# A Mamba-2 scan and a grouped attention: B-by-C products and turns of B moved within the chunk, maxima taken head by head, token weighting moved from VectorE to ScalarE

**Trace summary.** How to read it: one execution, slowest core, us unless ns; L and a number is a source line. 1 busy time by engine, 2 the same in 40 slices (tenths; PEclk the granted TensorE clock), 3 DMA queues, 4 the chain that set the end, 5 groups by cost and what they waited for, 6 DMA issues and landing times.

```text
span 2982.2 us, 47112 instructions
## 1 busy us (share of the span) xinstructions
PE 2865.0 (96%) x19366; PEld 2708.0 (91%) x19366; DVE 1765.5 (59%) x2612; ACT 1105.7 (37%) x1750; POOL 253.3 (8%) x197
## 2 busy tenths in 40 slices
PE   9999999997799999999999999999988899999997
PEld 5999999985589999999999999999844698999997
DVE  6567666646666655667564646467777738432334
ACT  5211226445865211146211126653333436211123
POOL 0000002000020000010000001000037611000002
PEclk9999999999999999999999999999999999999999
DMA  6445443420034444443443434522211133322233
GB/s 232 156 155 178 155 151 129 154 77 11 22 121 137 165 130 142 147 152 119 163 146 130 143 115 138 173 90 72 92 43 29 45 109 117 118 85 67 71 106 113
DMA packets 106967, 350.32 MB, mean 117 GB/s; under 512 B 11137, under 2 KB 29825, under 8 KB 106497
## 3 DMA queue, kind: packets, MB, share of 16 engines
q1 hardware_dynamic: 101122, 338.27, 34.4%
q10 hardware_dynamic: 5632, 9.05, 0.9%
HBM read 336.66 MB, written 10.62 MB: 116 GB/s over the span
## 4 chain that ended last, share of the span: by engine, by line
PE 86%; DVE 6%; ACT 3%; issue 3%; POOL 1%; DMA 0%; SPq 0%; ACTq 0%; DVEq 0%
PE P L1647 79%; PE P L1598 2%; ACT pb L865 1%; DVE st L1229 1%; PE P L1706 1%; PE P L1850 1%; PE P L1928 1%; POOL mraw L678 1%; DVE wl L1102 1%; PE P L1893 1%; POOL toff L682 0%; DVE xl L1142 0%; DVE toff L1429 0%; PE P L1966 0%; DVE ft L1134 0%
## 5 line engine op out<-in xcount | busy, mean ns | idle before, releaser
L1647 PE MATMUL P<-xh,wh 128*128 128x320 f32 x4016 | 1018.3, 313 | 7.1 <-DVE xl L1142 6.0
L1647 PE MATMUL P<-xl,wh 128*128 128x320 f32 x4016 | 1005.5, 309 | 0.0
L1647 PE MATMUL P<-xh,wl 128*128 128x320 f32 x4016 | 1005.1, 309 | 0.0
L751 ACT CAST wh<-raw 128x1024 fp32r<-128x1024 f32 (+1 forms) x431 | 482.2, 1120 | 964.2 <-PE P L1647 811.2
L1102 DVE TENSOR_TENSOR wl<-raw,wh 128x1024 fp32r<-128x1024 f32 (+1 forms) x431 | 565.9, 1313 | 292.1 <-ACT wh L751 292.0
L1647 PEld LDWEIGHTS P<-xh,wh 128*128 128x128 f32 x4016 | 696.0, 188 | 15.8 <-issue 6.9
L1647 PEld LDWEIGHTS P<-xl,wh 128*128 128x128 f32 x4016 | 695.7, 188 | 2.6 <-issue 0.2
L1647 PEld LDWEIGHTS P<-xh,wl 128*128 128x128 f32 x4016 | 695.9, 188 | 0.0
L1647 PE MATMUL P<-hh,wh 128*128 128x320 f32 x1408 | 382.3, 312 | 0.0
L1647 PE MATMUL P<-hl,wh 128*128 128x320 f32 x1408 | 377.1, 308 | 0.0
L1647 PE MATMUL P<-hh,wl 128*128 128x320 f32 x1408 | 376.9, 308 | 0.0
(11 more groups left out here) (238 smaller groups left out, 2443.0 us busy)
## 6 DMA issues: line engine op xcount, KB each, us to landing
raw<-wgu_d SPq DMA_DIRECT2D x216, 512.0 KB, 3.6
mraw<-wmod_d SPq DMA_DIRECT2D x128, 512.0 KB, 3.5
raw<-wdB_d SPq DMA_DIRECT2D x64, 704.0 KB, 4.0
raw<-wdA_d SPq DMA_DIRECT2D x32, 704.0 KB, 5.2
raw<-ain_d SPq DMA_DIRECT2D x28, 512.0 KB, 3.5
raw<-sz_d SPq DMA_DIRECT2D x26, 512.0 KB, 3.8
raw<-sx_d SPq DMA_DIRECT2D x24, 512.0 KB, 3.5
raw<-aout_d SPq DMA_DIRECT2D x16, 512.0 KB, 3.5
```

Source lines behind the costliest of these rows:

```text
L751: nc.scalar.copy(wh[:, u.u % SPLITS, 0:n], raw[:, u.u % 2, 0:n]).then_inc(hi_done, 1)
L1647: ins = nc.tensor.matmul(P[:, u.banks[i], 0:C], w[:, u.u % SPLITS, k * 128:(k + 1) * 128], m[:, k, C * h:C * h + C], start=(k == 0 and w i ...
```

**Timings so far.**

| what | value |
|---|---|
| median of 3 runs | 2984.36 us (2981.81 to 2991.09) |
| time of the profiled execution | 2983.99 us |
| its span in the profile | 2982.2 us |
| PE busy | 2865.0 us (96%) |
| DVE busy | 1765.5 us (59%) |
| ACT busy | 1105.7 us (37%) |
| POOL busy | 253.3 us (8%) |
| granted clock of TensorE, mean | 0.987 |

**Reference program.**

```python
def one_block(q_blk):                       # attention, 8 query heads, 2 key heads
    s = jnp.einsum('bqgrd,bkgd->bgrqk', q_blk, k) * scale
    p = jax.nn.softmax(s, axis=-1)
    return jnp.einsum('bgrqk,bkgd->bqgrd', p.astype(v.dtype), v)
...
cs = jnp.cumsum(dtc * a.reshape(G, E), axis=2)          # the scan
xdt = xc * dtc[..., None]
lmat = jnp.exp(jnp.where(tri, seg, -jnp.inf))
cb = jnp.einsum('bclgn,bcsgn->bclsg', cc, bc)           # products of B and C
y_diag = jnp.einsum('bclsge,bcsgep->bclgep', cb[..., None] * lmat, xdt)
decay_out = jnp.exp(cs[:, :, -1:] - cs)
chunk_states = jnp.einsum('bclgn,bclge,bclgep->bcgepn', bc, decay_out, xdt)
...
s_last, s_prev = lax.scan(step, s0, (chunk_states, chunk_decay))
y_off = jnp.einsum('bclgn,bcgepn,bclge->bclgep', cc, s_prev, jnp.exp(cs))
```

**Change tried.** Six edits, in two stages.

- In a global attention job VectorE takes the maximum of one head, negates and scales it, and then the other's; ScalarE waits for each head's own before that head's exponential. Other jobs are as before, with the count of the semaphore shifted by 16 (GLOBALS).
- In the scan, for the items of chunks 1, 2 and 3, ScalarE weights the tokens (`weighted`, eight activations with a scale per token, one per head of 64 columns), after the square of y of two items back and ahead of the second half's exponentials. VectorE keeps the weighting in the pre-pass and in chunk 0.
- TensorE forms the products of B and C for the next chunk after the second half of its segments and the state update, instead of ahead of its first segments. It turns B of a chunk one item later, between the part from the states and the second half of the segments, and ScalarE copies it out there, ahead of its weighting.

```diff
--- before.py
+++ after.py
@@ -153,6 +153,10 @@
 
 WIN = 128
 WINDOW = (0, 8, 24, 32)
+
+
+
+GLOBALS = 16
 
 
 def attention_jobs():
@@ -466,6 +470,10 @@
             b = 2 * (job.i % 2)
             return P[:, b:b + 2, 0:job.n]
 
+        def maxima(job, h):
+
+            return 2 * job.i + h + 1 if job.kind == "gl" else GLOBALS + job.i + 1
+
         def out_bank(job):
             return 7 if job.kind == "gl" else 6 + job.i % 2
 
@@ -858,10 +866,10 @@
 
             def exps(job):
                 i, q = job.i, job.i % 4
-                act.wait_ge(nm_done, i + 1)
                 if i >= 2:
                     act.wait_ge(tr_done, jobs[i - 2].g1)
                 for h in range(2):
+                    act.wait_ge(nm_done, maxima(job, h))
                     nc.scalar.activation(pb[:, i % 2, h, 0:job.n], score(job)[:, h, :], ACT.Exp, bias=st[:, 1, q, h:h + 1],
                                          scale=1.0 if job.kind[0] == "n" else HD ** -0.5,
                                          accum_out=st[:, 2, q, h:h + 1]).then_inc(p_done, 1)
@@ -966,6 +974,17 @@
                         act.wait_ge(em_add, 2 * i + hf)
                     A(eb, P[:, 1, :], ACT.Exp).then_inc(e_done, 1)
 
+                def weighted(i):
+
+                    j, g = ITEMS[i]
+                    n = STATES.index((j, g, 0))
+                    act.wait_ge(x_cp, i + 1)
+                    act.wait_ge(wdt_done, 1)
+                    act.wait_ge(s_sum, n - 1)
+                    for q in range(GH):
+                        ins = A(xw[:, n % 2, HD * q:HD * q + HD], xtok[:, i % 2, HD * q:HD * q + HD], ACT.Copy, scale=wdt[:, 0, j, GH * g + q:GH * g + q + 1])
+                    ins.then_inc(xw_done, 1)
+
                 def square_y(i):
                     j, g = ITEMS[i]
                     act.wait_ge(y_done, i + 1)
@@ -985,9 +1004,13 @@
                     if i >= 1:
                         square_y(i - 1)
                     if nxt < len(ITEMS):
+                        if i > 0 and ITEMS[i][1] == 0 and ITEMS[i][0] < BLK - 1:
+                            tokens_of(ITEMS[i][0])
+                        if 0 < ITEMS[nxt][0] < BLK - 1:
+                            weighted(nxt)
                         exps(nxt, 1)
-                        if ITEMS[nxt][1] == 0 and ITEMS[nxt][0] < BLK - 1:
-                            tokens_of(ITEMS[nxt][0])
+                        if nxt == 0:
+                            tokens_of(0)
 
                 def high_y(f):
                     act.wait_ge(y_done, GROUPS * (BLK - 1) + f // 4 + 1)
@@ -1226,9 +1249,16 @@
                     table = tb[job.t % 2].rearrange("p (h w c) -> p h w c", h=2, w=3)[:, :, w, :]
                     me(V.tensor_tensor(score(job)[:, :, 0:2 * WIN], score(job)[:, :, 0:2 * WIN], table, ALU.add))
                     me.wait()
+                factor = -1.0 if job.kind[0] == "n" else -HD ** -0.5
+                if job.kind == "gl":
+                    for h in range(2):
+                        me(V.reduce_max(mx[:, h:h + 1], score(job)[:, h, :], AXX))
+                        me.wait()
+                        V.tensor_scalar(nm[:, h:h + 1], mx[:, h:h + 1], factor, None, ALU.mult).then_inc(nm_done, 1)
+                    return
                 me(V.reduce_max(mx, score(job), AXX))
                 me.wait()
-                V.tensor_scalar(nm, mx, -1.0 if job.kind[0] == "n" else -HD ** -0.5, None, ALU.mult).then_inc(nm_done, 1)
+                V.tensor_scalar(nm, mx, factor, None, ALU.mult).then_inc(nm_done, 1)
 
             def shares(job):
                 i, q = job.i, job.i % 4
@@ -1432,7 +1462,7 @@
                                             ALU.mult).then_inc(offm_done, 1)
                         products(nxt, 0)
                         for n, x in enumerate(STATES):
-                            if n >= len(PREPASS) and x[0:2] == (j, g):
+                            if n >= len(PREPASS) and x[0:2] == (j, g) and j == 0:
                                 dve.wait_ge(x_cp, nxt + 1)
                                 weighted(n, xtok[:, nxt % 2, :])
                         products(nxt, 1)
@@ -1913,8 +1943,8 @@
                         else:
                             pe.wait_ge(x_cp, nxt)
                         turn_x(j, g, 2)
-                        if g == 0:
-                            products(j)
+                        if nxt == 0:
+                            products(0)
                         segments(nxt, 0)
                         if j:
                             if nxt == GROUPS:
@@ -1928,11 +1958,17 @@
                                 ins = mm(P[:, 4 + w, :], xs[:, XT + 4 + g, chunk(j)], (sf if w == 0 else sbw[:, j - 1, :])[:, 512 * g:512 * g + 512],
                                          start=True, stop=True)
                             ins.then_inc(off_done, 1)
+                        if i > 0 and ITEMS[i][1] == 0 and ITEMS[i][0] < BLK - 1:
+                            j = ITEMS[i][0]
+                            pe.wait_ge(s_done, len(PREPASS) + sum(1 for x in STATES[len(PREPASS):] if x[0] < j))
+                            turn_b(j, 7)
                         segments(nxt, 1)
                     if i >= 0:
                         j, g = ITEMS[i]
                         if j:
                             states_of(i)
+                        if nxt < len(ITEMS) and ITEMS[nxt][1] == 0:
+                            products(ITEMS[nxt][0])
                         pe.wait_ge(m_done, 2 * i + 2)
                         pe.wait_ge(x_cp, i + 1)
                         if i:
@@ -1947,10 +1983,9 @@
                                 for out, h in pair:
                                     ins = mm(out, toff[:, i % 2, 64 * h:64 * h + 64], ident, start=False, stop=True)
                         ins.then_inc(diag_done, 1)
-                    if nxt < len(ITEMS) and ITEMS[nxt][1] == 0 and ITEMS[nxt][0] < BLK - 1:
-                        j = ITEMS[nxt][0]
-                        pe.wait_ge(s_done, len(PREPASS) + sum(1 for x in STATES[len(PREPASS):] if x[0] < j))
-                        turn_b(j, 7)
+                    if nxt == 0:
+                        pe.wait_ge(s_done, len(PREPASS))
+                        turn_b(0, 7)
 
             def gated_totals():
```

**Estimate beforehand.** TensorE was taken to wait in both stages: for the attention's exponentials, and in the scan for VectorE's last product. 2984.4 - 10 (attention) - 14 (chunk changes) + 13 (ScalarE's weighting) = 2973.4 us, say 2973.5, range 2965 to 2983.

**Effect.** Run time stayed within half a per cent, down by 0.37%.

| | before | after |
|---|---|---|
| median | 2984.36 us | 2973.20 us |
| ratio of the runs | | 0.9963, 95% interval 0.9953 to 0.9973 |
| span of the profiled execution | 2982.2 us | 2970.8 us |
| DVE busy | 1765.5 us | 1752.8 us |
| ACT busy | 1105.7 us | 1128.3 us |

A forecast was written before the change was run, and what follows sets the result against it.

The forecast's parts named there:

- Attention, 0.67 us per job, 10 us in all: Global attention: first exponential starts after half the maximum, roughly 0.8 us, second half hidden; 0.67 us from each of 16 jobs.
- The change of chunk, 4.6 us at three changes, 14 us: Scan: B-by-C products behind the segments save TensorE's 3.09 us wait and 1.5 us of products, at three changes.
- ScalarE's weighting, 13 us of loss: Scan: eight weights ahead of ScalarE's exponential lengthen the loop by 1.1 us per item, 13 us over twelve items.
- the loop of the items: Scan: from VectorE's product over its evacuation to ScalarE's square and exponentials, GpSimd's add, back to the product; grows 1.1 us.
- 2.3 us of weights: Scan, ScalarE: eight weights of 64 columns, estimated at 0.29 us each, take 2.3 us per item.
- 0.8 us of slack: Scan: the exponential ends at 2288.27 and GpSimd starts its add at 2289.08, a slack taken off the weights' cost.
- 0.43 us by which GpSimd's add shortens: Scan: the add takes 1.29 us without VectorE beside it against 1.71 us, taken off the weights' cost.
- VectorE's own weighting wasn't limiting: Scan: the loop from VectorE's product back to it, not VectorE's weighting, was taken to set the pace; no size given.
- 1 us for the scan: Scan as a whole: 14 us gained at chunk changes against 13 us lost to weighting, about even, 1 us faster.

**Why the prediction was right in its total and in its direction, and where two of its terms were off.**

The kernel went from 2984.36 to 2973.20 us, ratio 0.9963 (0.9953 to 0.9973). 2973.5 us were forecast.

The main cause is the attention edit. With it alone, the scan left as it was, the kernel took 2974.36 us against 2983.20 us for the kernel before, measured beside it: 8.8 us. In the scan two effects of like size nearly cancel: with the moves of the products and turns added, the weighting still on VectorE, it took 2964.85 us, and the weighting on ScalarE, where the change puts it, brought it back to 2973.20 us. Each of the two is 4 to 5 us smaller than forecast, so the total within 0.3 us of the forecast is in part luck.

**Attention, 0.67 us per job, 10 us in all: right in sum, a little large per job.** The job's period fell by 0.54 us, from 4.92 to 4.38 us, 8.6 us over 16 jobs. The forecast let the first exponential start after half the maximum and hid the other half under it. The half maximum is 0.82 us as estimated, which gives the 0.67 us (1.49 - 0.82), but the second half isn't wholly hidden. In one job of the changed kernel, the second head's factor starts at 690.22 and its exponential only at 690.41, 0.86 us behind the first's at 689.55, where before they followed each other by 0.79 us. The first exponential starts 1.11 us behind the start of the maximum (689.55 - 688.44), where it took 1.73 us before (697.60 to 699.33): 0.62 us saved there, less 0.07 us, is the 0.54 us within rounding. The traces of before and after differ by 10.5 us in this stage. The other 1.9 us come with the clock: just behind the first job TensorE idled 3.58 us for ScalarE in the kernel before, and the granted clock was 0.71 in the stretch behind it, with the scores' matmuls of the next job at 2.08 us in place of 1.13:

```profile
674.50:682.80 8.30, 6.17 (x28) 3.87 (x30) 4.02 (x8) 2.90 (x7) 0.00 (x0) 0.71 0.01 3
```

The changed kernel, after an idle time of 3.04 us, had 1.00 in the same stretch:

```profile
674.00:679.60 5.60, 3.81 (x28) 2.54 (x28) 4.06 (x9) 3.01 (x7) 0.00 (x0) 1.00 0.02 4
```

(Columns: stretch, busy us of PE, PEld, DVE, ACT and POOL, granted clock, DMA share, GB/s.) 1.00 is the level of 2.4 GHz, and a mean of 0.71 has a part of the stretch at 1.2 GHz. The edit doesn't bring this surely: the kernel with the attention edit alone idled the same 3.04 us, had 0.54 over the 6 us that follow, and its stage gained 9.3 us.

**The change of chunk, 4.6 us at three changes, 14 us: the mechanism was right, the size too large, and one step was missing.** The forecast was that TensorE's products of B and C for the next chunk, formed behind the segments, save the 3.09 us wait for VectorE's last product and their own 1.5 us. With the products and the turns of B moved, and nothing else beside the attention edit, the kernel took 9.5 us less by the medians and 9.1 us less between the scan's items: 4.1 us for each of chunks 2 and 3, 2.6 us for chunk 4, and a loss of 1.4 us at chunk 1. The eight matmuls that took 1.5 us ran at a mean granted clock of 0.72; at 1.00 the same eight, at the entry of chunk 1, took 1.06 us. A part of the 4.1 us also comes with the clock, which was 0.95 in chunks 2 and 3 before and 1.00 with the moves; where only the clock parted two such chunks (34.61 us at 0.95 against 33.60 at 1.00) it was worth 1.0 us, so about 1 us of the 4.1 is an estimate for it.

The loss at chunk 1 is the clock too. Late products leave TensorE idle for 2.3 to 2.5 us ahead of the part from the states, early ones for 1.4 to 1.6 us. In two of four kernels with late products the granted clock then fell to 0.50 and the first interval of the chunk took 13.99 and 12.80 us; in the other two, one of them with the turns of B moved as well, it stayed at 1.00, and they took 11.80 and 11.35 us, the same as with early products (11.79 to 11.82 us with VectorE's weighting, 11.35 us with ScalarE's). So late products cost nothing there while the clock holds. That they make the fall more likely fits the rows, two of four against none of four, but is not shown.

The missing step is the turn of B. With the products moved alone, turns of B and weighting in their old places, the kernel had a ratio of 0.9955 to the kernel before, against 0.9961 with neither moved: the same within the intervals. The idle time went to the next wait in TensorE's order, 4.79 us ahead of the turn of B:

```profile
2252.81 1.11 PE L1869 MATMUL P<-cst,xs 128*128 128x128 f32 x4 [4.79 <-DVE sf L1395]
```

For chunks 2 and 3 the products' move needs that of the turns.

**ScalarE's weighting, 13 us of loss: the mechanism was right, and its size is 8 us.** The forecast lengthened the loop of the items by 1.1 us, twelve times: 2.3 us of weights, less 0.8 us of slack and 0.43 us by which GpSimd's add shortens. Against the kernel with both moves and VectorE's weighting it cost 8.4 us by the medians (9.0 us by the two ratios) and 7.9 us between the items: 9.1 us more in eleven intervals, and 1.2 us less at the entry of chunk 1, where that other kernel's clock was low for longer (0.76 against 0.87 over the interval). The estimate of 2.3 us for eight weights was 0.3 us too large; each is recorded at 0.333 us, and eight take 2.00 us from first to last:

```profile
L985 ACT ACTIVATE raw<-nbuf,wdt x96: 331/333/352, 2211.7 to 2317.1; 128x64 f32<-128x64 f32 x96
```

That is 0.30 us less per item, 3.6 us over twelve, and most of the difference between 13 and 8. With 2.00 us the forecast's own sum gives 0.77 us, and eight of the eleven intervals grew by 0.70 to 0.73 us. Two grew by 1.2 us: there ScalarE's copy of B, 0.57 us, stands ahead of the weights as well, which the forecast left out. The Trainium skill ("ScalarE: Activation LUTs", "What ACT_TABLE_LOAD costs") gives 186 ns and 0.833 ns per column for an activation, 93 ns more for each operand that is a pointer, and 93 ns of overlap back to back. By that page a weight of 64 columns with a pointer for its scale is estimated at 332 ns, and eight of them at 2.0 us; the trace agrees.

**"VectorE's own weighting wasn't limiting": half wrong.** It is not on the loop itself, but it lengthens what is. GpSimd's add of the second half runs beside VectorE's weighting and takes 1.72 us there, 1.28 us without it, 0.44 us per item. With the eight weights on ScalarE but behind the exponentials the kernel took 2960.17 us, 4.7 us less than with the weighting on VectorE, a difference that their intervals don't separate (0.9899 to 0.9937 and 0.9917 to 0.9950). The traces do: in chunk 3, with a granted clock of 1.00 in both, its four intervals took 1.50 us less, which makes 4.5 us over three chunks, an estimate. The 5.4 us by which all its items were shorter are near that by luck, since 2.6 us of them fell at the entry of chunk 1, mostly by the clock, and chunk 2 was 0.2 us longer at a lower one. The Trainium skill ("GPSIMD Engine Reference", "8. Key points") says that GpSimd shares its SBUF interfaces with VectorE and contends with VectorE instructions that have two SBUF inputs; VectorE's weighting is such a one, and the trace agrees. The forecast had this 0.43 us in its sum, but only as a rebate on ScalarE's place.

**The place of the weights is the cost of it.** The same eight activations behind the exponentials instead of ahead of them made the kernel 13.0 us faster, 2960.17 against 2973.20 us, with the items at 156.24 against 169.50 us; about 1.4 us of this is the clock at the entry of chunk 1 (an interval of 11.35 against 12.80 us). So the weighting on ScalarE is worth 4 to 5 us, and its place in the change costs about 12 us. The forecast named that loop rightly, from VectorE's product over y, the square and the exponentials to GpSimd's add. But its gain from the moves was 5 us too large and its loss from the weighting was 5 us too large, and only because the two misses cancel does the forecast 1 us for the scan meet the measured 1.4 us.

Open is why the kernel with ScalarE's weights and products and turns in their old places took 2984.44 us, 10.1 us above the attention edit alone, where its trace, of the quickest of ten executions, shows only 4.7 us more in the scan's items; the other nine had a lower mean granted clock (0.986 to 0.988 against 0.989), but none of them was traced. And open is what makes the granted clock fall in one kernel and not in another after nearly the same idle time: with early products for chunk 1 the first interval took 11.79 us in place of 13.99, but chunks 2 and 3 then ran at 0.95 and 0.91 in place of 1.00 and took 3.4 us more.

**What to carry to other kernels.**

Work that goes to an engine with idle time still has a place in that engine's order: put it behind the instruction that others wait for, since the same 2.0 us of work per item made the kernel 13.0 us slower ahead of it than behind it. Where an engine in fixed order meets two waits at the same boundary, moving one shows the other (4.79 us here), so list all of them before sizing the gain. And a reduction whose consumers need it in parts can be handed over in parts: the first part's time is saved, less what the second sticks out. Read the granted clock of a stretch before a difference of 1 or 2 us in it is put down to an edit: the entry of the scan's first middle chunk took 11.80 and 13.99 us in two kernels that both formed its products late.

**What the runs showed of the hardware that was not expected.**

- In the attention an idle time of TensorE of 3.58 us, in front of short work, was followed by a granted clock of 0.71 over 8.3 us. One of 3.04 us was followed by 1.00 in the changed kernel and by 0.54 over 6 us in the kernel with the attention edit alone. It moved this stage by 1 to 2 us.
- At the entry of the scan's first middle chunk TensorE idled 2.33 to 2.54 us in four kernels; in two of them the granted clock stayed at 1.00 and in two it fell to 0.50, where two matmuls took 2.07 us in place of 1.12 and the interval 1.4 to 2.2 us longer.
- GpSimd's add of 512 columns took 1.28 us without and 1.72 us beside VectorE's multiplication of two SBUF operands; a load off VectorE thus shortened another engine's work by a quarter, 0.44 us per item.
